# Input projection of a hybrid encoder layer: one float32 pass against two float32r passes of three products, with the turned rows kept in DRAM

**Profile.** One profiled execution on the slowest core, in us unless ns is written; L12 is line 12 of the kernel. 1 busy time (PEld: TensorE's weight loads), 2 busy tenths in 40 slices (PEclk: granted clock), 3 DMA queues, 4 the chain that ended last, 5 costly groups with the idle time before them and its releaser, 6 DMA issues. The chain is left out here.

```text
span 3395.9 us, 42658 instructions
## 1 busy us (share of the span) xinstructions
PE 2941.8 (87%) x13075; PEld 2019.0 (59%) x13075; DVE 2312.9 (68%) x2874; ACT 1558.7 (46%) x1980; POOL 592.2 (17%) x395
## 2 busy tenths in 40 slices
PE   6999999579999999996996599958999999999940
PEld 3776776434444444443664378747877778787730
DVE  2665565337777777774776544458888888888856
ACT  2323333003333333335553233217777777787744
POOL 0000000000000000002893000012323333332335
PEclk8999999669999999998997689969999999999975
DMA  6112111550111111100003433347577876678347
GB/s 250 50 47 70 51 41 59 174 142 19 38 31 24 37 33 23 37 13 7 1 0 130 142 122 125 120 154 272 209 276 274 305 292 241 230 271 317 146 173 309
DMA packets 237754, 446.17 MB, mean 131 GB/s; under 512 B 21377, under 2 KB 95197, under 8 KB 236925
## 3 DMA queue, kind: packets, MB, share of 16 engines
q1 hardware_dynamic: 222277, 397.67, 34.5%
q0 software_dynamic: 15408, 47.73, 3.7%
q10 hardware_dynamic: 8, 0.01, 0.0%
HBM read 367.45 MB, written 86.29 MB: 134 GB/s over the span
## 5 line engine op out<-in xcount | busy, mean ns | idle before, releaser
L2177 DVE TENSOR_TENSOR weights_rest<-w,weights_rounded 128x2048 fp32r<-128x2048 f32 x315 | 716.1, 2287 | 114.5 <-ACT weights_rounded L2110 113.4
L2110 ACT ACTIVATE weights_rounded<-w 128x2048 fp32r x315 | 602.7, 1922 | 144.1 <-PE ps_up L2032 74.0
L833 ACT ACTIVATE probs<-ps_scores 128x1024 f32<-128x1024 f32 x260 | 266.0, 1023 | 503.5 <-PE ps_scores L764 415.6
L856 DVE TENSOR_REDUCE part_max<-ps_max 128x1 f32<-128x512 f32 (+1 forms) x528 | 338.0, 677 | 193.6 <-PE ps_max L741 193.5
L425 PE MATMUL ps_proj<-w_in,n1T 128*128 128x512 f32 (+2 forms) x1152 | 346.6, 459 | 6.5 <-PEq L108 6.5
L2032 PE MATMUL ps_up<-weights_rounded,block_T_rounded 128*128 128x512 f32 x832 | 334.8, 402 | 5.8 <-DVE block_T_rest L2185 5.8
L2032 PE MATMUL ps_up<-weights_rounded,block_T_rest 128*128 128x512 f32 x832 | 325.8, 392 | 0.0
L2032 PE MATMUL ps_up<-weights_rest,block_T_rounded 128*128 128x512 f32 x832 | 324.5, 390 | 0.0
L774 PE MATMUL ps_attn<-probs,v 128*64 128x512 f32 x1040 | 283.6, 625 | 0.0
L425 PEld LDWEIGHTS ps_proj<-w_in,n1T 128*128 128x128 f32 x1152 | 196.6, 191 | 144.8 <-issue 130.3
L741 PE MATMUL ps_max<-kT,q_for_max 128*128 128x512 f32 (+1 forms) x528 | 191.2, 435 | 76.1 <-DVE part_max L856 41.5
(11 more groups left out here) (353 smaller groups left out, 4913.4 us busy)
## 6 DMA issues: line engine op xcount, KB each, us to landing
w<-in_w SPq DMA_DIRECT2D x96, 2048.0 KB, 11.9
expert_rows<-scratch_y SPq DMA_DIRECT2D x36, 512.0 KB, 8.9
w_ada_rest<-in_w_ada SPq DMA_DIRECT2D x5, 2048.0 KB, 15.6
scratch_qT<-qT_stage SPq DMA_DIRECT2D x18, 512.0 KB, 3.5
q_for_max<-scratch_qT SPq DMA_DIRECT2D x36, 256.0 KB, 5.7
q_rounded_twice<-scratch_qT SPq DMA_DIRECT2D x36, 256.0 KB, 4.4
mix_rows<-scratch_mix SPq DMA_DIRECT2D x18, 512.0 KB, 5.1
scratch_h<-h_rows SPq DMA_DIRECT2D x18, 512.0 KB, 2.6
```

Source lines behind the costliest of these rows:

```text
L833: act.activation(pf[:, slot(p, n), :], ps_s[:, n % 2, :], ACT.Exp).then_inc(exp_done, 1)
L856: nc.vector.tensor_reduce(mx[:, p, n // H, n % H:n % H + 1], ps_m[:, n % 2, 0:PART], AX.X, ALU.max).then_inc(m_taken, 1)
L2110: act.activation(split_piece(wh, s), raw_piece(s, buf[0]), ACT.Copy).then_inc(hi_done, 1)
L2177: nc.vector.tensor_tensor(split_piece(wl, s), raw_piece(s, buf), split_piece(wh, s).bitcast(F32), ALU.subtract).then_inc(lo_done, 1)
```

**Old kernel.**

| what | value |
|---|---|
| median of three runs | 3398.29 us (3397.72 to 3399.98) |
| span of the profiled execution | 3395.9 us |
| TensorE busy over the span | 2941.8 us, 87% |
| VectorE, ScalarE busy | 2312.9 us (68%), 1558.7 us (46%) |
| first input projection matmul starts | 42.37 us |
| last input projection matmul ends | 618.6 us |
| first load of attention group 0 is issued | 638.98 us |
| first matmul of attention group 1 starts | 732.60 us |
| projection matmuls, token rows out (L425) | 346.6 us busy, 1152 records |
| projection matmuls, channels out (L435) | 190.8 us busy, 864 records |
| from 170 to 640 us (470 us): TensorE, VectorE, ScalarE busy | 448.58, 270.74, 144.24 us |
| granted TensorE clock, 170 to 640 and 640 to 700 us | 0.98, 0.53 |

**Reference program.**

```python
D_MODEL = 1024
# columns of w_in: q 512, k 128, v 128, z 512, xbc 768, dt 16 (2064 in all)
def trunk(x, c, w_ada, b_ada, norm1_g, w_in, ...):
    mod = (jax.nn.silu(c) @ w_ada[l] + b_ada[l]).reshape(B, N_MOD, 1, D)
    shift1, scale1, gate1 = mod[:, 0], mod[:, 1], mod[:, 2]
    shift2, scale2, gate2 = mod[:, 3], mod[:, 4], mod[:, 5]
    n1 = rmsnorm(h, norm1_g[l]) * (1 + scale1) + shift1
    mix = hybrid_mixer(n1, w_in[l], ...)
    ...

def hybrid_mixer(hn, w_in, ...):
    proj = hn @ w_in
    q, k, v, z, xbc, dt_raw = jnp.split(proj, cuts, axis=-1)
    # attention on q, k, v; depthwise convolution (5 taps) and scans on xbc, dt; gate z
    ...
```

**Change tried.** The input phase becomes two passes. The first goes through 18 tiles of 128 rows and computes q, k, v, z and dt: 1280 columns and 16 of dt as three parts of 432. Every product is three float32r products: rounded rows by rounded weights, rounded rows by the weights' remainder, the rows' remainder by rounded weights. The rounding is a ScalarE copy and the remainder a VectorE subtraction, for w_in once and for the rows per tile. Each tile's turned rows (rounded and remainder, 1 MB) are stored to DRAM. The second pass loads the x/B/C columns of w_in (3 MB) into the place of the first part, rounds them, reads the turned rows back, 2 MB a step, makes three products of 256 columns each, and convolves. The six modulation parts move from the attention phase of group 0 into the first eight steps of the second pass, loaded by 128 rows of w_ada (1.5 MB) a step. Per-head norms use Sqrt and a reciprocal instead of Ln and Exp; some copies move from VectorE to ScalarE; the loops of the input phase are unrolled; group 0 clears released semaphores on GpSimd.

```diff
+PW_IN = 432
+W_IN_PARTS = ([(0, 432)], [(432, 416), (C_DT, 16)], [(848, 432)])
+W_SPLITS = 4
...
+                raw, at = w_in_part(S["w_in_whole"], n, 1), 0
                 for c0, width in parts:
-                    sp.dma_start(S["w_in"][:, :, c0:c0 + width], wi[:, :, c0:c0 + width]).then_inc(S["w_in_loaded"][n], 16)
-            sp.dma_start(S["w_ada_ahead"][:, :, :], wv[:, 0:KC // 2, mod_cols(MOD_FIRST, 0)]).then_inc(S["ada_ahead_in"], 16)
+                    sp.dma_start(raw[:, :, at:at + width], wi[:, :, c0:c0 + width]).then_inc(S["w_in_loaded"][n], 16)
+                    at += width
...
+            for j in range(2):
+                act.wait_ge(S["n1_whole"], j + 1)
+                act.activation(n1T[:, j, 0, :], n1[:, j, 1, :], ACT.Copy).then_inc(S["n1_rounded"], 1)
...
+            def store_n1(t):
+                sp.wait_ge(n1_ready, t + 1)
+                sp.dma_start(R["n1"][t], n1T[:, t % 2].bitcast(F32)).then_inc(n1_out[t % 2], 16)
...
+            def load_n1(s):
+                for u in range(2):
+                    sp.wait_ge(n1_out[u], 16 * (s + 1))
+                    sp.dma_start(ring[s % 2][:, u].bitcast(F32), R["n1"][2 * s + u]).then_inc(n1_in[s % 2], 16)
+            def load_ada(s):
+                sp.dma_start(wada[:, s % 2, :], I["w_ada"][0, s * P:(s + 1) * P, MOD_FIRST:MOD_LAST]).then_inc(ada_in[s % 2], 16)
...
+                if last:
+                    sp.wait_ge(x_turned, NT)
+                    load_n1(0)
+                    sp.wait_ge(proj[0], NT)
+                    wi = I["w_in"].rearrange("l (k p) n -> p (l k) n", p=P)
+                    for h in range(2):
+                        part = slice(h * KC // 2, (h + 1) * KC // 2)
+                        sp.dma_start(wx_whole[:, part, :], wi[:, part, C_XBC:C_XBC + D_XBC]).then_inc(wx_in[h], 16)
...
+            for s in range(NST):
+                if s + 2 < NST:
+                    sp.wait_ge(xbc_ready, (s + 1) * 3)
+                    load_n1(s + 2)
+                    if s + 2 < KC:
+                        sp.wait_ge(ada_used, s + 1)
+                        load_ada(s + 2)
...
+            def round_w(n):
+                act.wait_ge(S["w_in_loaded"][n], 16 * len(W_IN_PARTS[n]))
+                for c in range(W_SPLITS):
+                    part = slice(c * KC // W_SPLITS, (c + 1) * KC // W_SPLITS)
+                    act.activation(w_in_part(S["w_in"], n, 0)[:, part, :], w_in_part(S["w_in_whole"], n, 1)[:, part, :], ACT.Copy).then_inc(w_rounded, 1)
+            def round_wx(h):
+                act.wait_ge(wx_in[h], 16)
+                act.wait_ge(proj[1], NT)
+                for k in range(h * KC // 2, (h + 1) * KC // 2):
+                    act.activation(wx[0][:, k, :], wx_whole[:, k, :], ACT.Copy).then_inc(wx_rounded, 1)
...
+            for n in range(3):
+                round_w(n)
+            x_rms(2)
+            for t in range(NT):
+                last = t == NT - 1
+                if 3 <= t + 2 < NT:
+                    x_rms(t + 2)
+                take_0(t)
+                if t + 2 < NT:
+                    norm_x(t + 2)
+                if t > 0:
+                    keep_qk(t - 1)
+                if 2 <= t + 1 < NT:
+                    round_n1(t + 1)
+                take_1(t)
+                if last:
+                    round_wx(0)
+                head_rms(t)
+                take_2(t)
+            round_wx(1)
+            keep_qk(NT - 1)
+            act.wait_ge(qr_ready, NT)
+            for s in range(NST):
                 for r in range(3):
+                    act.wait_ge(xbc_ready, s * 3 + r + 1)
...
+            def project(t, r):
+                whole, rest = (n1T[:, t % 2, h, :].rearrange("p (k n) -> p k n", k=KC) for h in range(2))
+                wh, wl = w_in_part(S["w_in"], r, 0), w_in_part(S["w_in"], r, 1)
+                pe.wait_ge(n1_ready, t + 1)
+                wait(pe, taken[r], t)
+                out = ps_o[:, r, 0:PW_IN]
+                for k in range(KC):
+                    if t == 0:
+                        pe.wait_ge(w_ready, r * W_SPLITS + k * W_SPLITS // KC + 1)
+                    nc.tensor.matmul(out, whole[:, k, :], wh[:, k, :], start=(k == 0), stop=False)
+                    nc.tensor.matmul(out, whole[:, k, :], wl[:, k, :], start=False, stop=False)
+                    last = nc.tensor.matmul(out, rest[:, k, :], wh[:, k, :], start=False, stop=(k == KC - 1))
+                last.then_inc(proj[r], 1)
...
+            def project_xbc(s, r):
+                for h in range(2):
+                    if r == 0:
+                        pe.wait_ge(n1_in[s % 2], 32 * (s // 2 + 1))
+                wait(pe, taken[r], NT) if s == 0 else pe.wait_ge(raw_ready, (s - 1) * 3 + r + 1)
+                whole, rest = (ring[s % 2][:, :, h, :].rearrange("p u (k n) -> p k u n", k=KC) for h in range(2))
+                for c in range(2):
+                    cols = slice((2 * r + c) * P, (2 * r + c + 1) * P)
+                    out = ps_o[:, r, c * ST:(c + 1) * ST]
                     for k in range(KC):
-                        last = nc.tensor.matmul(ps_o[:, r, at:at + n], n1T[:, p, k, j * P:(j + 1) * P], w[:, k, c0:c0 + n],
-                                                start=(k == 0), stop=(k == KC - 1))
-                    at += n
-                last.then_inc(proj[r], 1)
...
+                        if s == 0 and r == 0 and c == 0:
+                            pe.wait_ge(wx_ready, k + 1)
+                        nc.tensor.matmul(out, wx[0][:, k, cols], whole[:, k], start=(k == 0), stop=False)
+                        nc.tensor.matmul(out, wx[1][:, k, cols], whole[:, k], start=False, stop=False)
+                        last = nc.tensor.matmul(out, wx[0][:, k, cols], rest[:, k], start=False, stop=(k == KC - 1))
+                last.then_inc(xbc_ready, 1)
+            def modulate(s):
+                pe.wait_ge(ada_in[s % 2], 16 * (s // 2 + 1))
+                if s == 0:
+                    pe.wait_ge(n1_whole, NT)
+                for j in range(NJ):
+                    last = nc.tensor.matmul(ps_mod[side_rows(j), j // MOD_SIDE, :], S["csilu"][:, s, :], wada[:, s % 2, j * MOD_PART:(j + 1) * MOD_PART],
+                                            start=(s == 0), stop=(s == KC - 1), skip_group_check=True)
+                last.then_inc(ada_used, 1)
+            for t in range(NT):
+                project(t, 0)
+                if 2 <= t + 1 < NT:
+                    turn_x(t + 1)
+                if t > 0:
+                    turn_qk(t - 1)
+                project(t, 1)
+                project(t, 2)
+            for s in range(NST):
+                project_xbc(s, 0)
+                project_xbc(s, 1)
+                if s == 0:
+                    turn_qk(NT - 1)
+                if s < KC:
+                    modulate(s)
+                project_xbc(s, 2)
...
+            def rest_w():
+                for n in range(len(W_IN_PARTS) * W_SPLITS):
+                    r, c = divmod(n, W_SPLITS)
+                    part = slice(c * KC // W_SPLITS, (c + 1) * KC // W_SPLITS)
+                    dve.wait_ge(w_rounded, n + 1)
+                    nc.vector.tensor_tensor(w_in_part(S["w_in"], r, 1)[:, part, :], w_in_part(S["w_in_whole"], r, 1)[:, part, :],
+                                            w_in_part(S["w_in"], r, 0)[:, part, :].bitcast(F32), ALU.subtract).then_inc(w_ready, 1)
+            def rest_wx(h):
+                for k in range(h * KC // 2, (h + 1) * KC // 2):
+                    dve.wait_ge(wx_rounded, k + 1)
+                    nc.vector.tensor_tensor(wx[1][:, k, :], wx_whole[:, k, :], wx[0][:, k, :].bitcast(F32), ALU.subtract).then_inc(wx_ready, 1)
...
+            def rest_n1(t):
+                dve.wait_ge(n1_rounded, t + 1)
+                nc.vector.tensor_tensor(n1T[:, t % 2, 1, :], n1[:, t % 2, 1, :], n1T[:, t % 2, 0, :].bitcast(F32),
+                                        ALU.subtract).then_inc(n1_ready, 1)
...
+            rest_w()
             dve.wait_ge(consts_in, 48)
             own.link(nc.vector.tensor_scalar(gain[:, 0:NH, :], gain[:, 0:NH, :], HD ** -0.5, None, ALU.mult))
-            dve.wait_ge(pool_zero, 1)
-            nc.vector.sem_inc(conv_ready, 1)
-            for s, p, g in steps(dve):
-                last = isinstance(s, int) and s == NST - 1
-                own.at(PROLOGUE + FIRST + (s - 1) * STEP if g else PROLOGUE)
-                split.at(s * 4)
-                heads(s, g, 0)
-                keep_qk(s, 0)
-                heads(s, g, 1)
-                keep_qk(s, 1)
-                if not last:
-                    affine(s + 1, 1 - p, 1, 0)
-                    affine(s + 1, 1 - p, 1, 1)
+            for t in range(NT):
+                last = t == NT - 1
+                if t > 0:
+                    heads(t - 1)
+                if t + 2 < NT:
+                    invert_x(t + 2)
+                if 2 <= t + 1 < NT:
+                    affine(t + 1)
+                if t > 0:
```

(190 more changed lines are left out.)

270 lines of the change are left out of this document (110 added, 160 removed).

**Estimate beforehand.** TensorE was taken to bound the input stage before and after. 77 us from the input phase and 50 us from the first attention group sum to 127 us, 3398 - 127 = 3271 us; forecast 3272 us, range 3240 to 3312.

**Effect.** The edit saved 3.8% of the run time.

| | before | after |
|---|---|---|
| median | 3398.01 us (3396.77 to 3399.98) | 3269.47 us (3266.28 to 3271.8) |
| ratio | | 0.962, 95% interval 0.9607 to 0.9634 |
| first projection matmul | 42.37 us | 48.13 us |
| last projection matmul | 618.6 us | 531.2 us |
| first load of attention group 0 | 638.98 us | 549.70 us |

The kernel is 129 us faster. Of the 127.9 us between the profiled spans, 89.3 lie in the setup and input phases, 33.1 in attention group 0, 5.5 behind it. Nearly all of these 5.5 us are won in the scans, whose code is the same: the last value product of attention group 1 starts 122.4 us earlier and the backward scan starts 127.6 us earlier. No run explains them.

The account below looks back on a forecast made before the run.

Parts of the forecast that it names:

- TensorE bounds both passes; the split work on VectorE and ScalarE hides.: Input phase: in pass one a tile takes 16.5 us of TensorE against some 12 us of VectorE, so TensorE still bounds it.
- 0.196 us for a product of 432 columns.: Pass one of the input phase: 1296 float32r products of 432 columns at 0.196 us each, 254 us.
- 0.125 us for a product of 256 columns, because a record of 16 columns costs 0.116 us for its weight load.: Pass two of the input phase: 1296 products of 256 columns with the weight load showing, 0.125 us each, 162 us.
- Turning x, q and k: 41 us.: Pass one: turning x, q and k adds 41 us of TensorE to the 254 us of products.
- Hand-over 11 us.: Between the passes: loading and rounding the x/B/C weights leaves about 11 us exposed.
- The modulation parts add 14 us to pass two.: Pass two: the modulation parts moved there from attention group 0 add 14 us.
- Pass two ends at 541 us and the input phase 77 us earlier.: Pass two ends near 541 us instead of 618.6; last convolution and modulation rows take it to 562 instead of 639.
- 42.4 + 7 + 254 + 41 + 11 + 162 + 14: Input phase terms: old first matmul, rounding w_in (7), pass one's products (254), turning (41), hand-over (11), pass two's products (162), modulation (14).
- the tail behind pass two: End of the input phase: last convolution and modulation rows, from near 541 us to 562 us.
- The first wait of attention group 0 shrinks from 25.7 to 6 us.: Attention group 0: first group no longer waits behind 11 MB of modulation weights, so 25.7 us becomes about 6.
- not 50: Attention group 0: shorter waits (25.7 to 6, 14.7 to 5 us), modulation products (14.6) and rows (some 5) gone, another 50 us.

**Why the prediction was right, and where only its sum was.**

The forecast was 3272 us and the kernel took 3269.47, 129 us less than before. The main cause is that TensorE paces the input projection and three float32r products cost it less than one float32 product. With one float32 product put in their place and the rest left alone, the kernel took 3354.88 us, 0.9854 of the kernel before on the same chip where the changed kernel takes 0.962: 80 us more. Taken in turn, the parts add up to the 129 us: 29 for the two passes with float32 products and the modulation where it was (3373.26 us, ratio 0.9914), 72 for the float32r products on top of that (3303.51 us, ratio 0.9702), and 28 for moving the modulation on top of both (0.962). The last is the least certain, 21 to 35 us by the intervals. Of the 29 us, some 23 go by their size to the columns of dt, which no longer have a product of their own: joined to k and v in the kernel before, they gave 23.5 us.

Point by point:

- *TensorE bounds both passes; the split work on VectorE and ScalarE hides.* Right. TensorE is busy 247.80 of 247.80 us in the long stretch of pass one and 168.16 of 168.20 us in that of pass two, and a fourth product in both made the kernel 121 us slower, of the 136 us that its spacing gives.
- *0.196 us for a product of 432 columns.* Right: 0.195. The estimate took the 0.016 us above the columns' own time from the 512-column products of the experts. The Trainium skill (TensorE: Matmul & The Clock Gate, Back-to-back issue gap) gives N/2.4 + 2.5 ns for an isolated matmul, by which 432 columns would be an estimated 182.5 ns, and 131 ns for a sustained stream at 512 columns. This trace shows 195 ns at 432 columns and 229 ns at 512, above both.
- *0.125 us for a product of 256 columns, because a record of 16 columns costs 0.116 us for its weight load.* The size is near: 0.120, so 155.5 us for pass two instead of 162. The reason is not shown. 0.120 us is as near to the 16-column record as it is to the columns' own 0.107 us plus the 0.013 to 0.016 us that the wider products show too, and the trace doesn't tell which of the two sets it. It does show that weight load and columns overlap; in sequence they would be 0.22 us, an estimate from the two. The same page (LDWEIGHTS) gives columns/1.2 ns, an estimated 107 ns for 128 columns; the 16-column records, 0.116 to 0.12 us apart, lie about a tenth above it.
- *Turning x, q and k: 41 us.* Too much. It added the lengths of records that overlap. A tile takes 16.0 us (109.13 to 125.14 us), of which 72 products of 0.195 us are 14.0; the 2.0 us left make some 34 us over the pass. But pass one also had a wait of 6.2 us and two stretches at half clock (granted 0.51 from 48.1 to 52.6 us, 0.52 from 76.2 to 80 us) that the sum left out, so it came to 295.5 us where the prediction's 254 + 41 are 295.
- *Hand-over 11 us.* 8.6 us idle, and about 5.7 us more, since the next 39 products took 10.4 us, at first at the pace of the weights' split and then at half clock, where at 0.12 us they take 4.7.
- *The modulation parts add 14 us to pass two.* That is TensorE's share, and the phase hardly felt it: with the modulation taken out of pass two TensorE was done 14.5 us earlier, but the phase ended only 2.8 us earlier, held by the convolution and the store of its one output buffer.
- *Pass two ends at 541 us and the input phase 77 us earlier.* It ended at 531.2 us, and the phase 89 us earlier. The prediction's own terms don't reach 541: 42.4 + 7 + 254 + 41 + 11 + 162 + 14 = 531.4 us. Ten microseconds of the 541 have no term, and the named ones hit the measured end, with errors of some microseconds each way in them. The other 2.5 us are the tail behind pass two, 18.5 us instead of 21.
- *The first wait of attention group 0 shrinks from 25.7 to 6 us.* This is the step that failed. 25.7 us is all of TensorE's idle time since its last projection matmul, and is put down to what came last. In the kernel before the load was issued only at 638.98 us and the matmul began at 644.30, 5.3 us later; the 20 us ahead of it are the last convolution and its stores. They were counted a second time, since the end of the input phase was a term of its own. After the change the same row still says 23.7 us, and 5.2 of them are the load. Attention group 0 gained 33 us and not 50: 13.5 us of a real wait behind the modulation weights, 16 us of products and rows behind its last tile, and 3.5 us spread.

That the sum came out is luck: 12 us too little in the input phase, and 5.5 us behind attention group 0 that the forecast doesn't have, stand against 17 us too much in attention group 0. The sum was better than its terms.

The timelines of the kernel before, where the two halves of the 25.7 us can be told apart: the DMA issue, then the matmul.

```profile
638.98 1.32 SPq L687 DMA_DIRECT2D q_for_max<-scratch_qT  x2
```

```profile
644.30 0.79 PE L741 MATMUL ps_max<-kT,q_for_max 128*128 128x256 f32 x2 [25.72 <-DMA q_for_max<-scratch_qT]
```

The prediction also never named the end of the 16-column products as a gain. It summed the new columns and so had it in the total, but a reader of it would put these 23 us down to float32r.

**What to carry to other kernels.**

Where TensorE is the pace and the data is float32, count the spacing of the records at full clock. Here one float32 product was two records (0.43 us each for 512 columns, about two cycles of 2.4 GHz a column), and three float32r products were three of about one cycle a column (0.229 us each for 512, 0.195 for 432): 0.86 against 0.69 us. A product of 16 columns took 0.12 us a record, far above its columns' own time, so join a narrow product to a neighbour first. Add up the named terms of a forecast again before trusting the total. A wait row at a phase border covers all the idle time since the engine's last work; look up when the awaited transfer was issued before counting it as a price. Work that is moved into a stage costs what that stage has no slack for: ask which chain is next in line. Here it was the convolution and the store of its one output buffer: 17 to 21 us a step, against 19.3 us of TensorE with the modulation products in pass two and 17.3 without them.

**What the runs showed of the hardware.**

- The granted clock after a pause: TensorE was idle 8.6 us at the hand-over and then ran 10.5 us at 0.50, in the end with products of 256 columns 0.21 us apart, before it was back at 1.00 with 0.12 us. The same happened at the first projection matmuls, behind 10.9 us of idle time (0.51 from 48.1 to 52.6 us, 0.36 us for 432 columns against 0.195 after), and, with four products instead of three, behind 5.6 us (0.63 from 425.8 to 432.0 us, 1.00 from 432.0 to 436.0).
- A product of 16 float32 columns takes 0.12 us a record, more than half of one of 256 (0.217 us).
